# A decoder step on eight cores: the order and the engines of the last steps are rearranged

## The edit

Five things change in the last steps; of these, the sample's gate spread, gating and residual are split into two parts, rows 0 to 95 (three quarters, `WIDE_ROWS`) ahead of the narrow blocks and rows 96 to 127 (`LAST_ROWS`) behind them. The last quarter's square goes from ScalarE to VectorE. The prompt's last 256 columns are squared in two calls of 128 columns. The product of the first half of the output with the final weights goes from VectorE to GpSimd. The gate's spreads alternate between banks 3 and 4 and wait for a new semaphore, `gate_used`. The part left out declares that semaphore.

```diff
--- before.py
+++ after.py
@@ -326,10 +326,11 @@
             "p (c n) -> p c n", c=CONV_C)
 
         GATE_ROWS_BANKS = (ADA_BANK, 5)
-        GATE_BANKS = (3, 4, 0, 1, 3)
+        GATE_BANKS = (3, 4, 3, 4, 3)
         FGB_BANK = 2
         X1T_BANK = 0
         XS_BANK = 2
+        WIDE_ROWS, LAST_ROWS = slice(0, P - C_ROWS), slice(P - C_ROWS, P)
 
         head_loaded = sem("head_loaded")
         qrows_loaded = sem("qrows_loaded")
...
@@ -529,6 +531,10 @@
             nc.gpsimd.tensor_add(hf[:, :, SAMPLE:COLS], hf[:, :, SAMPLE:COLS], mod(SH2)[:, :, 1:2]
                                  ).then_inc(h2_sample_ready, 1)
 
+            gp.wait_ge(x2_ready, 2)
+            gp.wait_ge(final_copied, 1)
+            nc.gpsimd.tensor_mul(y_sb[:, 0:D // 2], x2[:, 0:D // 2], fgb[:, 0:D // 2]).then_inc(x2_scaled, 1)
+
         @block.scalar
         def _(act):
             act.wait_ge(head_loaded, 16)
@@ -668,12 +674,12 @@
                 nc.scalar.activation(junk[:, cs], x2[:, cs], ACT.Square, accum_out=ssq[:, at:at + 1]
                                      ).then_inc(x2_squared, 1)
 
-            def add_partial(dst, at, before):
+            def add_partial(at, before):
 
                 act.wait_ge(x2_squared, at + 1)
-                nc.scalar.activation(tail[:, dst:dst + 1], ssq[:, at:at + 1], ACT.Identity, scale=1.0 / D, bias=before
+                nc.scalar.activation(tail[:, at:at + 1], ssq[:, at:at + 1], ACT.Identity, scale=1.0 / D, bias=before
                                      ).then_inc(partial_ready, 1)
-
+                act.wait_ge(partial_ready, at + 1)
 
             act.wait_ge(ff2_done, FF_C)
             for half in range(2):
@@ -682,24 +688,24 @@
             act.wait_ge(sample_summed, 1)
             nc.scalar.copy(x2s[:], banks[:, XS_BANK, 0:QCOLS]).then_inc(sample_copied, 1)
             square_columns(slice(0, D // 2), 2, 0)
-            add_partial(5, 0, eps[:, 0:1])
-            square_columns(slice(D // 2, 3 * QCOLS), 3, 1)
-            act.wait_ge(partial_ready, 1)
-            add_partial(0, 1, tail[:, 5:6])
-            square_columns(slice(3 * QCOLS, D), GATE_BLOCKS, 2)
-            act.wait_ge(x2_squared, 3)
-            act.wait_ge(partial_ready, 2)
-            nc.scalar.activation(tail[:, 1:2], ssq[:, 2:3], ACT.Sqrt, bias=tail[:, 0:1], scale=1.0 / D
+            add_partial(0, eps[:, 0:1])
+            square_columns(gate_cols(2), 3, 1)
+            add_partial(1, tail[:, 0:1])
+            act.wait_ge(sample_ready, 1)
+            nc.scalar.activation(sample_junk[WIDE_ROWS, :], x2s[WIDE_ROWS, :], ACT.Square, accum_out=ssq[WIDE_ROWS, 5:6]
+                                 ).then_inc(sample_squared, 1)
+            square_columns(gate_cols(3), 4, 2)
+            add_partial(2, tail[:, 1:2])
+            square_columns(gate_cols(4), 5, 3)
+            act.wait_ge(x2_squared, 4)
+            nc.scalar.activation(tail[:, 4:5], ssq[:, 3:4], ACT.Sqrt, bias=tail[:, 2:3], scale=1.0 / D
                                  ).then_inc(last_root, 1)
-            act.wait_ge(sample_ready, 1)
-            nc.scalar.activation(sample_junk, x2s[:], ACT.Square, accum_out=ssq[:, 5:6]
-                                 ).then_inc(sample_squared, 1)
             act.wait_ge(last_rstd, 1)
             act.wait_ge(x2_scaled, 1)
-            nc.scalar.activation(y_sb[:, 0:D // 2], y_sb[:, 0:D // 2], ACT.Identity, scale=tail[:, 2:3]
+            nc.scalar.activation(y_sb[:, 0:D // 2], y_sb[:, 0:D // 2], ACT.Identity, scale=tail[:, 6:7]
                                  ).then_inc(out_ready[0], 1)
             act.wait_ge(sample_total, 1)
-            nc.scalar.activation(tail[:, 3:4], banks[:, SIDE_BANK, 511:512], ACT.Sqrt, bias=eps[:, 0:1], scale=1.0 / D
+            nc.scalar.activation(tail[:, 5:6], banks[:, SIDE_BANK, 511:512], ACT.Sqrt, bias=eps[:, 0:1], scale=1.0 / D
                                  ).then_inc(sample_root, 1)
 
         @block.vector
@@ -926,19 +932,24 @@
                 if f + EARLY_FF < FF_C:
                     hid_low(f + EARLY_FF)
 
-            times_gate = {}
-
             def times(j):
                 v.wait_ge(gate_spread, j + 1)
                 cs = gate_cols(j)
                 v.wait_ge(acc_copied, 1 + cs.start // (D // 2))
-                times_gate[j] = step(nc.vector.tensor_mul(x2[:, cs], x2[:, cs],
-                                                          banks[:, GATE_BANKS[j], 0:cs.stop - cs.start]))
+                nc.vector.tensor_mul(x2[:, cs], x2[:, cs], banks[:, GATE_BANKS[j], 0:cs.stop - cs.start]
+                                     ).then_inc(gate_used, 1)
 
             def plus(j):
                 cs = gate_cols(j)
-                v.wait_ge(v_step, times_gate[j])
+                v.wait_ge(gate_used, j + 1)
                 nc.vector.tensor_add(x2[:, cs], x2[:, cs], x1t[:, cs]).then_inc(x2_ready, 1)
+
+            def add_sample(rows, spreads):
+                v.wait_ge(sample_copied, 1)
+                v.wait_ge(sample_gate_spread, spreads)
+                done = step(nc.vector.tensor_mul(x2s[rows, :], x2s[rows, :], banks[rows, SIDE_BANK, 0:QCOLS]))
+                v.wait_ge(v_step, done)
+                nc.vector.tensor_add(x2s[rows, :], x2s[rows, :], xs_q[rows, :]).then_inc(sample_ready, 1)
 
             add_gate_rows(1)
             times(0)
@@ -946,32 +957,30 @@
             plus(0)
             plus(1)
             add_gate_rows(2)
-            v.wait_ge(x2_ready, 2)
-            nc.vector.tensor_mul(y_sb[:, 0:D // 2], x2[:, 0:D // 2], fgb[:, 0:D // 2]).then_inc(x2_scaled, 1)
             times(2)
             add_gate_rows(3)
             plus(2)
+            add_sample(WIDE_ROWS, 1)
             add_gate_rows(4)
             times(3)
             plus(3)
             times(4)
             plus(4)
-            v.wait_ge(sample_copied, 1)
-            v.wait_ge(sample_gate_spread, 1)
-            done = step(nc.vector.tensor_mul(x2s[:], x2s[:], banks[:, SIDE_BANK, 0:QCOLS]))
-            v.wait_ge(v_step, done)
-            nc.vector.tensor_add(x2s[:], x2s[:], xs_q[:]).then_inc(sample_ready, 1)
+            add_sample(LAST_ROWS, 2)
+            v.wait_ge(sample_ready, 2)
+            nc.vector.scalar_tensor_tensor(sample_junk[LAST_ROWS, :], x2s[LAST_ROWS, :], 1.0, x2s[LAST_ROWS, :],
+                                           ALU.mult, ALU.mult, accum_out=ssq[LAST_ROWS, 5:6]
+                                           ).then_inc(sample_squared, 1)
             v.wait_ge(last_root, 1)
-            nc.vector.reciprocal(tail[:, 2:3], tail[:, 1:2]).then_inc(last_rstd, 1)
+            nc.vector.reciprocal(tail[:, 6:7], tail[:, 4:5]).then_inc(last_rstd, 1)
             v.wait_ge(last_rstd, 1)
             v.wait_ge(x2_ready, GATE_BLOCKS)
-            nc.vector.scalar_tensor_tensor(y_sb[:, D // 2:D], x2[:, D // 2:D], tail[:, 2:3], fgb[:, D // 2:D],
+            nc.vector.scalar_tensor_tensor(y_sb[:, D // 2:D], x2[:, D // 2:D], tail[:, 6:7], fgb[:, D // 2:D],
                                            ALU.mult, ALU.mult).then_inc(out_ready[1], 1)
             v.wait_ge(sample_root, 1)
-            nc.vector.reciprocal(tail[:, 4:5], tail[:, 3:4]).then_inc(sample_rstd, 1)
+            nc.vector.reciprocal(tail[:, 7:8], tail[:, 5:6]).then_inc(sample_rstd, 1)
             v.wait_ge(sample_rstd, 1)
-            v.wait_ge(sample_ready, 1)
-            nc.vector.scalar_tensor_tensor(ys_sb[:], x2s[:], tail[:, 4:5], final_rows, ALU.mult, ALU.mult
+            nc.vector.scalar_tensor_tensor(ys_sb[:], x2s[:], tail[:, 7:8], final_rows, ALU.mult, ALU.mult
                                            ).then_inc(sample_out_ready, 1)
 
         @block.tensor
@@ -1203,14 +1212,17 @@
             def spread_gate(j):
                 if j == 0:
                     wait_read(pe, ("ff1", FF_C - 1))
-                if j == 2:
-                    pe.wait_ge(acc_copied, 2)
-                if j == 4:
-                    pe.wait_ge(x2_ready, 1)
+                if j >= 2:
+                    pe.wait_ge(gate_used, j - 1)
                 pe.wait_ge(gate_rows_ready, j + 1)
                 nc.tensor.matmul(banks[:, GATE_BANKS[j], 0:GATE_COLS[j][1]], pick_p[:], gate_rows[:, gate_cols(j)],
                                  start=True, stop=True, skip_group_check=True).then_inc(gate_spread, 1)
 
+
+            def sample_spread(j):
+                return nc.tensor.matmul(banks[j * C_ROWS:(j + 1) * C_ROWS, SIDE_BANK, 0:QCOLS], pick_s[:, 0:C_ROWS],
+                                        gate_rows[:, j * QCOLS:(j + 1) * QCOLS], start=True, stop=True,
+                                        skip_group_check=True)
 
             for f in range(FF_C):
                 ff2_products(f)
@@ -1229,16 +1241,15 @@
                                         skip_group_check=True)
             last.then_inc(sample_summed, 1)
             spread_gate(2)
+            for j in range(QUADS - 1):
+                last = sample_spread(j)
+            last.then_inc(sample_gate_spread, 1)
```

(9 more changed lines are left out.)

## The program it belongs to

```python
mod = (c_act @ w_ada[l] + b_ada[l])[:, None, :]
sh1, sc1, g1, sh2, sc2, g2 = jnp.split(mod, N_MOD, axis=-1)
...
h = rmsnorm(x, norm2_g[l]) * (1 + sc2) + sh2
x = x + g2 * (jnp.square(jax.nn.relu(h @ w_ff1[l])) @ w_ff2[l])
...
return rmsnorm(x, final_g)
```

## Baseline

| what | value |
|---|---|
| time, median of 3 runs (lowest to highest) | 236.22 us (235.85 to 236.44) |
| profiled execution, span of the slowest core | 235.0 us |
| spans of the eight cores in it | 232.9 to 235.0 us |
| busy share: TensorE, VectorE, ScalarE, GpSimd | 89%, 61%, 41%, 8% |
| shares of the whole chain of waits | PE 79%, DMA 10%, issue 3%, DVE 3%, ACT 2% |
| last product of the MLP ends (L1178) | 221.37 us |
| prompt's last block finished by VectorE (L941) | 229.40 us |
| square root of the prompt's last norm starts (L692) | 230.14 us |
| sample's output finished by VectorE (L974), the chain's last work | 232.64 us |

### One profiled run, no edit

How to read it: one execution, slowest core, us unless ns; L and a number is a source line. 1 busy time by engine, 2 the same in 40 slices (tenths; PEclk the granted TensorE clock), 3 DMA queues, 4 the chain that set the end, 5 groups by cost and what they waited for, 6 DMA issues and landing times.

```text
span 235.0 us, 5257 instructions; the slowest of 8 cores (232.9 to 235.0 us)
## 1 busy us (share of the span) xinstructions
PE 208.4 (89%) x1692; PEld 180.6 (77%) x1692; DVE 143.5 (61%) x298; ACT 96.8 (41%) x227; POOL 17.7 (8%) x45
## 2 busy tenths in 40 slices
PE   0297398999999999998699999999999999999880
PEld 0275256999999859995499999999889899998440
DVE  0117124089999234332246788887888888889874
ACT  0449240003100244222355665555565555567133
POOL 7500000000662000000000000000000000000000
PEclk9999855699999999999979999999999999999998
DMA  5999999999999999999999999999999999999602
GB/s 161 273 326 332 339 350 347 318 350 333 335 351 342 342 336 282 336 336 338 346 343 356 326 342 339 333 349 339 343 310 308 339 340 342 351 346 349 236 1 95
DMA packets 11115, 73.78 MB, mean 314 GB/s; under 512 B 1472, under 2 KB 1616, under 8 KB 2640
## 3 DMA queue, kind: packets, MB, share of 16 engines
q1 hardware_dynamic: 10832, 73.40, 93.0%
q0 software_dynamic: 256, 0.04, 0.1%
HBM read 72.77 MB, written 0.67 MB: 312 GB/s over the span
## 4 chain that ended last, share of the span: by engine, by line
PE 79%; DMA 10%; issue 3%; DVE 3%; ACT 2%; SPq 2%; ACTq 0%; DVEq 0%
PE banks L1036 46%; PE banks L1178 18%; DMA raw<-w_stream 10%; PE banks L1008 4%; PE banks L986 2%; PE banks L998 2%; SPq L446 1%; PE banks L1058 1%; PE banks L1196 1%; PE banks L1096 1%; PE banks L1211 1%; PE banks L1137 1%; PE banks L1023 1%; DVE wlo L893 1%; DVE gate_rows L914 0%
## 5 line engine op out<-in xcount | busy, mean ns | idle before, releaser
L1036 PEld LDWEIGHTS banks<-hf,raw 128*128 128x128 f32 x784 | 99.6, 198 | 3.9 <-issue 1.4
L1036 PE MATMUL banks<-hf,raw 128*128 128x129 f32 (+3 forms) x784 | 100.1, 286 | 1.2 <-DVE hf L880 1.2
L893 DVE TENSOR_TENSOR wlo<-raw,whi 128x1024 fp32r<-128x1024 f32 x32 | 39.2, 1225 | 16.7 <-ACT whi L648 16.7
L901 DVE SCALAR_TENSOR_TENSOR acc_s<-raw,hidf,acc_s 128x1024 f32<-128x1024 f32 x31 | 39.6, 1279 | 0.0
L1178 PE MATMUL banks<-whi,hid 128*128 128x512 f32 x128 | 37.4, 414 | 0.0
L648 ACT CAST whi<-raw 128x1024 fp32r<-128x1024 f32 x32 | 33.2, 1041 | 0.0
L796 DVE SCALAR_TENSOR_TENSOR dc<-gl_ext,head,dc 128x128 f32<-128x128 f32 x78 | 23.9, 372 | 0.8
L1178 PEld LDWEIGHTS banks<-whi,hid 128*128 128x128 f32 x128 | 21.7, 189 | 3.2 <-issue 0.4
L628 ACT ACTIVATE relu<-banks 128x129 f32<-128x129 f32 x32 | 9.0, 281 | 31.5 <-PE banks L1036 31.4
L1178 PE MATMUL banks<-wlo,hid 128*128 128x512 f32 x64 | 20.1, 395 | 0.7 <-DVE wlo L893 0.7
L986 PE MATMUL banks<-raw,cact 128*32 128x256 f32 x128 | 10.9, 477 | 5.2 <-DMA raw<-w_stream 5.2
(11 more groups left out here) (147 smaller groups left out, 154.5 us busy)
## 6 DMA issues: line engine op xcount, KB each, us to landing
raw<-w_stream SPq DMA_DIRECT2D x66, 1024.0 KB, 26.7
raw<-w_stream SPq DMA_DIRECT2D x5, 512.0 KB, 16.7
head<-head_in SPq DMA_DIRECT2D x1, 880.0 KB, 6.2
y_out<-sq SPq DMA_DIRECT2D x2, 256.0 KB, 2.2
qrows<-q_in POOLq DMA_DIRECT2D x8, 5.0 KB, 8.1
new_out<-new SPq DMA_DIRECT2D x1, 126.0 KB, 22.5
ys_out<-ys_sb SPq DMA_DIRECT2D x1, 16.0 KB, 2.0
```

The costliest lines, as they stand in the source:

```text
L893: nc.vector.tensor_sub(wlo[:, s, :], slot(("ff2", f, 0)), whi[:, s, :].bitcast(F32)).then_inc(lo_ready, 1)
L901: nc.vector.scalar_tensor_tensor(acc_s[:], slot(unit), weight, acc_s[:], ALU.mult, ALU.add).then_inc(w2_read, 1)
L1036: last = nc.tensor.matmul(banks[:, bank_of(tile), 0:src.shape[-1]], slot(unit)[:, k * P:(k + 1) * P], src, start=(k == 0), stop=(k == KD - ...
```

## Forecast, written ahead of the run

From 221.4 us a chain of short TensorE, VectorE and ScalarE steps, not loads, was taken to set the end; 0.48 + 0.87 - 0.1 + 0.3, about 1.5 us, gave 237.7 us, 8 times in 10 between 237.0 and 238.3 us.

## Timing with the edit

The edit cost 0.68% of the run time.

The changed kernel takes 237.93 us (median of 4 runs, 237.23 to 237.99) against 236.29 us before (4 runs): ratio 1.0068, 95% interval 1.0047 to 1.0088, so 1.1 to 2.1 us slower. The forecast of 237.7 us, slower, lies 0.2 us from it.

What follows compares the result with a forecast made beforehand.

Steps and rivals of the forecast that it cites:

- TensorE's spreads ahead of the narrow gate products: On TensorE before the narrow gate products: three of the sample's four spreads now stand there and add 0.48 us.
- VectorE's product and sum of 96 rows: On VectorE before the second narrow bias add: the sample's early work costs as much as with all rows, 0.87 us.
- The two together: At the narrow blocks: second bias add 1.3 us later, prompt's last block ending near 230.65 instead of 229.40 us.
- How it acts: At the narrow blocks: the second narrow bias add starts 1.3 us later; its spread and the prompt's last block follow.
- The shorter last square: Behind the prompt's last block: squaring 128 columns instead of 256 gives back about 0.1 us.
- The square on VectorE and the last quarter at full length: On VectorE ahead of the reciprocal: full-length product and sum, then the square, about 0.45 us more, of which 0.3 shows.
- GpSimd's product gives nothing: Output product moved to GpSimd: about 1.6 us long, done before 227.5 us; on VectorE it lay in a wait, gaining nothing.

## Afterwards

### Why the prediction was right, and which term missed

The main cause of the slowdown is work of the sample, placed in the queues of TensorE and VectorE ahead of the prompt's last two gate blocks. That part of the change alone, put into the kernel before, gave a ratio of 1.0064 (the whole change: 1.0068). It ends the sample's output 12.75 us after ScalarE's first copy of the MLP's result, exactly like the changed kernel, against 11.18 us before. Of these 1.57 us, 1.23 us are there when the prompt's last block ends (9.16 against 7.93 us after that copy); the other 0.34 us come behind it.

The prediction's sum was 0.48 (TensorE's three spreads) + 0.87 (VectorE's early product and sum) - 0.1 (the shorter square) + 0.3 (the square on VectorE) = 1.55 us. All moments below count from the same copy:

- **TensorE's spreads ahead of the narrow gate products, 0.48 us:** with three of the sample's spreads moved there and nothing else changed, the prompt's last block ended 0.43 us later and the sample's output 0.45 us later. Right.
- **VectorE's product and sum of 96 rows, 0.87 us:** the last block ended at 9.16 us with both, at 8.36 us with the spreads alone: 0.80 us. The sample work took its 0.86 us, and fewer rows did not make it shorter (0.41 and 0.42 us for 96 rows as for 128). Right. The Trainium skill's page "VectorE: DVE Perf Modes" (section on the TRN2 errata) has (N + 151) / 0.96 ns for a float32 sum of N columns, a formula in columns alone; worked out for 256 columns that is an estimate of 424 ns. The trace agrees: the sums of 32, 96 and 128 rows took 0.42 us each.
- **The two together:** the prediction added them up to 1.35 us, though its own moments had the last block only 1.25 us later. Measured were 1.23 us.
- **How it acts:** the prediction let the last block follow from the second narrow bias add and its spread. With this bias add moved ahead of the sample's work, it came 0.86 us sooner, but the last block only 0.28 us. So VectorE's queue carries most of this term, and only 0.28 us of it hang on the bias add. The Trainium skill's page "PSUM — Partial Sum Buffer" (Engine vs sequencer instructions) calls VectorE's queue a strict FIFO. This is what the swap shows: the same 0.86 us stood in the way at either place.
- **The shorter last square, -0.1 us: this step failed.** The prediction took it off the end, but it never reached the end. In the changed kernel the root was done at 10.39 us, while VectorE got to the reciprocal only at 10.72 us, behind its own square; with and without the split of the prompt's square the sample's output ended at 12.75 us. Nor did the root come sooner: it started 0.94 us after the last block (0.76 us before). The partial sum between the two squares was still running when the last columns were ready, and a pause of 0.3 us stood ahead of it. With the sample's gate, residual and square put back behind the last block and the rest of the change kept, the split showed at the end: the output 0.47 us later than before, ratio 1.0024. By estimate some 0.28 us of this are that pause.
- **The square on VectorE and the last quarter at full length, 0.3 us:** behind the last block the changed kernel needs 3.59 us, the one before 3.25 us, so 0.34 us. Right in size. With the sample's part alone, but the whole square on ScalarE, the output ended 3.39 us after the last block where TensorE's last product took 0.35 us, and 3.58 us after it on two cores where that product took 0.56 us. So 0.20 us at most are the price of dividing the square. For the other 0.14 us the traces show that the sample's last sum ends 0.98 us after the block instead of 0.85 us; its product starts 0.03 us after the block's end, where the whole one started 0.09 us before it. Why is not shown.
- **GpSimd's product gives nothing, 1.6 us long:** it gave nothing, and took 1.27 us, not 1.6, done 5.9 us ahead of its use. Against 0.68 us on VectorE it is 1.9 times slower; the Trainium skill's page "GPSIMD Engine Reference" (Engine selection) gives about two times for two inputs, and the trace agrees.

That the sum came out within 0.1 us is in part luck, because errors cancel: some 0.1 us too much for the two queues, against 0.1 us taken off for the shorter square that never came.

### What to carry over

Work can be moved forward for free only into a queue's idle time, up to its length: from the third gate block on, VectorE idled 0.4 us and less at each wait in the kernel before, and the sample's 96 rows needed 0.86 us. Splitting by rows gains nothing where an instruction's length goes by columns, as VectorE's does here: three quarters early and one quarter late paid for the product and the sum twice. A split that shortens the last step also puts its bookkeeping (here a partial sum of 0.3 us) ahead of that step, so look at how far apart the two inputs come before splitting. And before a gain is taken off the end, look at which queue gets to the meeting point last: a root that is ready sooner gives nothing while the engine that waits for it has other work.

### What the runs showed of the hardware

Where ScalarE had the sample's early square or the partial sum of the split square to do, its trace has a pause of about 0.3 us with nothing to wait for. With the sample's gate, residual and square back behind the last block it is 0.32 us ahead of the second square; in the changed kernel it makes a partial sum come 0.39 us after its square instead of 0.1 us. The instruction behind the pause is another one in each of these kernels, but its place in ScalarE's program is the same: the 24th entry from its first copy of the MLP's result, waits and accumulator reads counted, on all eight cores of four kernels. A pause of 0.32 us stands 256 entries earlier too, in the changed kernel and in the one before. In the other three kernels the 24th entry is the accumulator read of a square of 0.42 us, and no pause shows there. And in all seven kernels a packet of the instruction queue (q14) moves 0.6 to 1.0 us after the 24th entry starts. This points to the loading of instructions; no run tested it.

With the sample's part alone, but the whole square on ScalarE, TensorE's last product (128 columns to one) came 2.05 us after its work before, and cores differed. The stretches of TensorE in this trace, on core 4 and then on core 5 (us, busy, granted clock, share of DMA, GB/s):

```profile
232.00:233.00 1.00, 0.00 (x0) 0.51 0.00 0
...
233.30:234.00 0.70, 0.56 (x2) 0.50 0.04 12
```

```profile
232.00:233.00 1.00, 0.27 (x2) 1.00 0.00 0
```

On core 5 the granted clock was still 1.00 (2.4 GHz) and the product took 0.35 us; on core 4 it had fallen to 0.50 (1.2 GHz) while TensorE idled, the product took 0.56 us, and the sample's output came at 12.74 instead of 12.55 us. The changed kernel shows both as well: behind 1.98 us of idle time the product took 0.35 us on four cores and 0.56 us on the other four. There the output ended between 12.74 and 12.76 us on all eight. Core 4 of the changed kernel:

```profile
230.39 0.56 PE L1253 MATMUL banks<-ssq,pick_s 128*128 128x1 f32 x2 [1.98 <-DVE gate L971]
```

```profile
230.59 0.72 ACT L705 ACTIVATE sq<-sq,tail 128x512 f32<-128x512 f32 x1 [0.63 <-DVE tail L975]
231.21 0.24 ACT L708 ACTIVATE tail<-banks,eps 128x1 f32<-128x1 f32 x1
```

ScalarE's own output product (until 231.31 us) outlasts TensorE's (until 230.95 us), so the lower clock costs nothing there. In the kernel before the product took 0.35 us on all eight cores, behind 1.95 us of idle time. The length of the idle time alone doesn't decide it: with the sample's work back behind the last block TensorE idled 2.40 us, and the product took 0.35 us on all five cores where nothing came late. So the lower clock can cost 0.2 us at the end, where TensorE's last product is awaited, and only on some cores.
